# Hybrid attention layer: group B's scores as fp32 quarters of the array, high units turned by row halves, and a new order to the output

## The edit

- Group B's scores are no longer three fp32r matmuls with both heads' queries on a diagonal. Keys and queries are kept in plain fp32 (`kT`, `qb_T`), and each head's scores are a matmul of its own with 64 contraction rows and 64 output rows: a quarter of the array. Two units are made together, so that four such quarters follow each other, one in each quarter of the array. Odd pairs of heads have their two heads swapped in the output (`side`).
- The low parts of the turned keys and queries (`store_turned_lo`) and the zeroing of their diagonal blocks fall away.
- High units are turned in sixteen transposes of 64 rows, one row half after the other, into two banks of PSUM, instead of eight of 128 rows.
- The four low units come first and have a buffer of probabilities each; transposed probabilities have two buffers for either kind.
- The low parts of `WO1` are made by GpSimd instead of VectorE.
- The order on all engines from K7 to the output is new: `scores(2)` lies inside `keys(7)`, turning K7 and the first probabilities inside the last quarter of `own("GB")`, and the output parts 0 to 4 between the last units.

```diff
...
-UNITS = [(0, 0), (1, 0), (2, 0), (0, 1), (3, 0), (1, 1), (2, 1), (3, 1)]
-
-GATE_STEPS = [5, 7, 8, 9]
-Y_STEPS = [7, 9, 10]
+UNITS = [(p, u) for u in range(2) for p in range(NP)]
...
+        kT = place("kT", [P, NT, NK, P], F32, r_h)
...
-        prob_low = [place(f"prob_low{i}", [P, 1, HALF], F32, (r_kv, r_n + 6144)[i]) for i in range(2)]
         prob_high = [place(f"prob_high{i}", [P, 2, HALF], F32, r_kv + 4096 * (1 + i)) for i in range(2)]
-        pT_b = [place(f"pT_b{u}", [P, 4 + 4 * u, P], F32, r_kv + (2048, 12288)[u]) for u in range(2)]
+        pT_high = [place(f"pT_high{i}", [P, 2, NT, CHUNK], F32, (r_kv + 12288, r_n + 2048)[i]) for i in range(2)]
...
-        qb_hi, qb_lo = (place(f"qb_{n}", [P, NP, 2, P], F32R, o_q + o) for n, o in (("hi", 0), ("lo", 4096)))
+        qb_T = place("qb_T", [P, NP, P], F32, o_q)
+        prob_low = [place(f"prob_low{i}", [P, 1, HALF], F32, (r_kv, r_n + 6144, o_q + 2048, o_q + 4096)[i]) for i in range(NP)]
+        pT_low = [place(f"pT_low{i}", [P, 4, P], F32, (r_kv + 2048, o_q + 6144)[i]) for i in range(2)]
...
+        def is_high(m):
+            return UNITS[m][1] == 1
+
+        def side(m, r):
+
+            return half_rows(r ^ UNITS[m][0] % 2)
 
         def prob_b(m):
-            return (prob_high if UNITS[m][1] else prob_low)[kind_no(m) % 2]
-
-        def score_bank(u):
-            return ps[:, 0:2, :] if u else ps[:, 2:3, :]
+            return prob_high[m % 2] if is_high(m) else prob_low[m]
+
+        def score_bank(m):
+            first = (2, 6, 2, 0)[m] if m < NP else 2 * (m % 2)
+            return ps[:, first:first + 1 + UNITS[m][1], :]
+
+        def low_turn_bank(m):
+            return 4 if m == 2 else 5
...
+            for pair in range(4):
+                ks = slice(2 * pair, 2 * pair + 2)
+                pool.wait_ge(s_whi, split_no("WO1", pair))
+                nc.gpsimd.tensor_tensor(w_lo[0][:, ks, :], w_raw[:, ks, :], f32(w_hi[0][:, ks, :]),
+                                        ALU.subtract).then_inc(s_wolo[1], 1)
...
+                elif name == "QB":
+                    act.wait_ge(s_cum, 1)
+                    act.wait_ge(s_toepw, 16)
+                    nc.scalar.activation(qb_T[:, :, :], src, ACT.Copy, scale=G_b).then_inc(s_turned, 1)
+                else:
+                    nc.scalar.copy(kT[:, int(name[1]), 0:NP, :], src).then_inc(s_turned, 1)
...
             split_hi("WO0", range(3))
             square("K7")
             store_turned("K6")
+            split_hi("WO0", [3])
             root("K7")
             nc.scalar.activation(warm, x_r[:, 0:1], ACT.Exp)
             exp_scores(0)
             exp_scores(1)
+            exp_scores(2)
             store_turned("K7")
-            split_hi("WO0", [3])
             store_probs(0)
+            exp_scores(3)
+            store_y_hi(0)
+            split_hi("WO1", [0])
+            store_probs(1)
+            split_hi("WO1", [1])
+            exp_scores(4)
+            store_probs(2)
+            store_probs(3)
+            exp_scores(5)
+            store_probs(4)
+            split_hi("WO1", [2])
             tanh(1, "GB", sig_b)
-            store_y_hi(0)
-            for s in range(2, NH + 3):
-                if 3 <= s < NH + 2:
-                    store_probs(s - 2)
-                if s in GATE_STEPS:
-                    store_gate_T(GATE_STEPS.index(s) + 1)
-                if s < NH:
-                    exp_scores(s)
-                if 4 <= s < 8:
-                    split_hi("WO1", [s - 4])
-                if s in Y_STEPS:
-                    store_y_hi(Y_STEPS.index(s) + 1)
+            exp_scores(6)
+            exp_scores(7)
+            store_probs(5)
+            split_hi("WO1", [3])
+            store_gate_T(1)
+            store_probs(6)
+            store_y_hi(1)
+            store_gate_T(2)
+            store_probs(7)
+            store_y_hi(2)
+            store_gate_T(3)
+            store_gate_T(4)
+            store_y_hi(3)
...
-            def store_turned_lo(name):
-                dve.wait_ge(s_thi, normed_no(name))
-                src = turned_bank(name)
-                if name == "QB":
-                    dve.wait_ge(s_qbz, 2)
-                    for r in range(2):
-                        for u in range(2):
-                            last = nc.vector.scalar_tensor_tensor(
-                                out=qb_lo[half_rows(r), :, u, half_rows(r)], in0=src[half_rows(r), :, half_rows(u)],
-                                scalar=G_b[half_rows(r)], in1=f32(qb_hi[half_rows(r), :, u, half_rows(r)]),
-                                op0=ALU.mult, op1=ALU.subtract)
-                    last.then_inc(s_tlo, 1)
-                else:
-                    t = int(name[1])
-                    nc.vector.tensor_tensor(hT_lo[:, t, 0:NP, :], src, f32(hT_hi[:, t, 0:NP, :]),
-                                            ALU.subtract).then_inc(s_tlo, 1)
...
-            split_out_lo("WO0", range(2))
+            split_out_lo("WO0", [0])
+            bias_scores(2)
+            split_out_lo("WO0", [1])
+            bias_scores(3)
+            split_out_lo("WO0", [2])
             sum_squares("K7")
+            split_out_lo("WO0", [3])
             scaled("K7")
-            store_turned_lo("K6")
-            bias_scores(1)
-            split_out_lo("WO0", [2])
-            store_turned_lo("K7")
-            scale_gate(0)
-            split_out_lo("WO0", [3])
-            scale_gate(1)
+            for m in range(NP):
+                scale_gate(m)
+            store_y_lo(0)
+            bias_scores(4)
+            bias_scores(5)
+            store_probs(4)
+            bias_scores(6)
+            bias_scores(7)
+            store_probs(5)
             set_gates(1, "GB", gate_b)
-            bias_scores(2)
-            store_y_lo(0)
-            for s in range(3, NH + 3):
-
-                if s < NH - 1:
-                    bias_scores(s)
-                if s - 2 < NH and UNITS[s - 2][1]:
-                    store_probs(s - 2)
-                if s == NH - 1:
-                    bias_scores(s)
-                if s <= NH:
-                    scale_gate(s - 1)
-                if s in Y_STEPS:
-                    store_y_lo(Y_STEPS.index(s) + 1)
-                if UNITS[s - 3][1]:
-                    store_weighed(s - 3)
-                if 5 <= s < 9:
-                    split_out_lo("WO1", [s - 5])
+            for m in range(NP, NH):
+                scale_gate(m)
+            store_weighed(4)
+            store_probs(6)
+            store_y_lo(1)
+            store_weighed(5)
+            store_probs(7)
+            store_y_lo(2)
+            store_weighed(6)
+            store_y_lo(3)
+            store_weighed(7)
...
+            def quarter(m, r, half):
+                p, u = UNITS[m]
+                return nc.tensor.matmul(score_bank(m)[side(m, r), half, :], qb_T[half_rows(r), p, half_rows(u)],
+                                        kT[half_rows(r), 4 * half:4 * half + 4, p, :], start=True, stop=True)
+
             def scores(m):
-                p, u = UNITS[m]
-                if before(m) is not None:
-                    pe.wait_ge(s_L, before(m) + 1)
-                elif u:
-                    pe.wait_ge(s_tlo, low_no("K7"))
-                else:
-                    pe.wait_ge(s_tlo, low_no("K3"))
+
+                if m == 0:
+                    pe.wait_ge(s_turned, normed_no("K3"))
                     pe.wait_ge(s_gate, 1)
-                for half in range(1 + u):
-                    tiles = slice(4 * half, 4 * half + 4)
-                    mm = three(score_bank(u)[:, half, :], qb_hi[:, p, u, :], qb_lo[:, p, u, :],
-                               hT_hi[:, tiles, p, :], hT_lo[:, tiles, p, :], True, True)
-                mm.then_inc(s_S, 1)
-
-            def bank_5_read(m):
-                if m == 0:
-                    pe.wait_ge(s_ya, 1)
-                elif UNITS[m - 1][1]:
-                    pe.wait_ge(s_ptd, high_no(m - 1))
-                else:
+                elif m == 2:
+                    pe.wait_ge(s_L, 1)
+                    pe.wait_ge(s_kn, normed_no("K6"))
+                elif m == 4:
+                    pe.wait_ge(s_turned, normed_no("K7"))
+                    pe.wait_ge(s_L, 4)
+                else:
+                    pe.wait_ge(s_L, m)
+                for half in range(1 + UNITS[m][1]):
+                    for n in (m, m + 1):
+                        for r in range(2):
+                            mm = quarter(n, r, half)
+                        if half == UNITS[n][1]:
+                            mm.then_inc(s_S, 1)
...
+            def turn_probs(m):
+                pe.wait_ge(s_E, m + 1)
+                if is_high(m):
                     pe.wait_ge(s_pta, m)
-
-            def turn_probs(m):
-                u = UNITS[m][1]
-                pe.wait_ge(s_E, m + 1)
-                if u and before(m) is not None:
-                    pe.wait_ge(s_pta, before(m) + 1)
```

(174 more changed lines are left out.)

69 lines of the change are left out of this document (23 added, 46 removed).

## What the kernel has to compute

```python
# D_MODEL = SEQ = 1024, HEAD_DIM = 64, 8 heads in each group, fp32 throughout
h = rms_norm(x, norm_gain)
proj = einsum('bsd,de->bse', h, w_in)
qa, ka, va, ga, qb, kb, vb, gb, fb = split(proj, SPLITS)
# group A: sliding window over two chunks of 64, GQA, sinks, relative bias
ya = window_attention(rms_norm(qa), rms_norm(ka), va, sinks, rel_bias_table)
# group B: causal attention over all keys with a forget bias
log_f = log_sigmoid(fb + b_forget); c = cumsum(log_f, axis=1)
s = einsum('bqhd,bshd->bhqs', rms_norm(qb), rms_norm(kb)) / sqrt(64) + c[q] - c[s]
yb = einsum('bhqs,bshd->bqhd', softmax(where(key <= query, s, -1e30)), vb)
y = concatenate([ya * silu(ga), yb * silu(gb)])
x = x + einsum('bse,ed->bsd', y, w_out)
```

## Where the time went without the edit

| | |
|---|---|
| time, median of 3 runs | 182.23 us (182.12 to 182.44) |
| profiled execution, its own time | 183.45 us |
| its span, slowest core (core 1) | 181.7 us (cores: 178.4 to 181.7) |
| TensorE matmul busy | 173.2 us, 95% |
| TensorE weight load busy | 153.0 us, 84% |
| VectorE busy | 123.4 us, 68% |
| ScalarE busy | 110.1 us, 61% |
| GpSimd busy | 28.4 us, 16% |
| granted TensorE clock, mean of core 1 | 0.989 |
| chain that ended last | TensorE 77%, DMA and its queue 17% |

### One profiled run, no edit

One profiled execution on the slowest core, in us unless ns is written; L12 is line 12 of the kernel. 1 busy time (PEld: TensorE's weight loads), 2 busy tenths in 40 slices (PEclk: granted clock), 3 DMA queues, 4 the chain that ended last, 5 costly groups with the idle time before them and its releaser, 6 DMA issues.

```text
span 181.7 us, 3193 instructions; the slowest of 8 cores (178.4 to 181.7 us)
## 1 busy us (share of the span) xinstructions
PE 173.2 (95%) x1206; PEld 153.0 (84%) x1206; DVE 123.4 (68%) x239; ACT 110.1 (61%) x199; POOL 28.4 (16%) x27
## 2 busy tenths in 40 slices
PE   7799999599999999999999999999999999999991
PEld 7799999499999989788788888887888868878890
DVE  0366648867799742795888785999089977958302
ACT  3387758940295466644779799955168679861300
POOL 2910000039300000200000051762032000000000
PEclk9999999789999999999999999999999999999999
DMA  4999999930006096019479984489640652030003
GB/s 81 195 319 264 254 371 324 329 120 5 4 22 211 1 261 204 0 34 350 139 193 249 231 281 129 162 265 366 161 115 6 228 123 108 4 115 4 0 0 117
DMA packets 12590, 28.82 MB, mean 159 GB/s; under 512 B 1336, under 2 KB 4128, under 8 KB 11296
## 3 DMA queue, kind: packets, MB, share of 16 engines
q1 hardware_dynamic: 12576, 28.64, 52.7%
HBM read 28.07 MB, written 0.56 MB: 158 GB/s over the span
## 4 chain that ended last, share of the span: by engine, by line
PE 77%; SPq 10%; DMA 7%; issue 2%; DVE 1%; DVEq 0%; ACT 0%; ACTq 0%
PE ps L1114 18%; PE ps L1116 17%; PE ps L1115 17%; PE ps L1167 14%; DMA xs<-xT_in 7%; PE ps L1110 6%; SPq L324 6%; SPq L356 3%; PE ps L1361 3%; PE ps L1261 1%; PE ps L1180 1%; DVE prob_high L1027 1%; DVE w_raw L1105 1%; PE ps L1284 1%; PE ps L1221 0%
## 5 line engine op out<-in xcount | busy, mean ns | idle before, releaser
L1167 PE MATMUL ps<-vf_hi,hT_hi 128*128 128x256 f32 (+1 forms) x128 | 36.2, 291 | 3.2 <-issue 2.2
L499 ACT CAST w_hi<-w_raw 128x1024 fp32r<-128x1024 f32 (+1 forms) x32 | 30.7, 989 | 12.9 <-DVE x_sq L798 6.8
L1167 PE MATMUL ps<-vf_lo,hT_hi 128*128 128x256 f32 (+1 forms) x128 | 35.9, 288 | 0.0
L1167 PE MATMUL ps<-vf_hi,hT_lo 128*128 128x256 f32 (+1 forms) x128 | 35.9, 288 | 0.0
L804 DVE TENSOR_TENSOR w_lo<-w_raw,w_hi 128x1024 fp32r<-128x1024 f32 (+1 forms) x24 | 27.1, 1172 | 8.0 <-ACT w_hi L499 8.0
L1167 PEld LDWEIGHTS ps<-vf_hi,hT_hi 128*128 128x128 f32 x128 | 24.5, 194 | 3.8 <-issue 2.4
L1114 PE MATMUL ps<-w_hi,hT_hi 128*128 128x512 f32 x64 | 25.5, 399 | 0.0
L1116 PE MATMUL ps<-w_hi,hT_lo 128*128 128x512 f32 x64 | 25.0, 391 | 0.0
L1115 PE MATMUL ps<-w_lo,hT_hi 128*128 128x512 f32 x64 | 24.9, 389 | 0.0
L1167 PEld LDWEIGHTS ps<-vf_lo,hT_hi 128*128 128x128 f32 x128 | 24.5, 194 | 0.2 <-DVE vf_lo L873 0.2
L1167 PEld LDWEIGHTS ps<-vf_hi,hT_lo 128*128 128x128 f32 x128 | 24.4, 194 | 0.0
(11 more groups left out here) (165 smaller groups left out, 343.3 us busy)
## 6 DMA issues: line engine op xcount, KB each, us to landing
w_raw<-w_main_in SPq DMA_DIRECT2D x10, 1024.0 KB, 7.4
w_raw<-w_out_in SPq DMA_DIRECT2D x4, 1024.0 KB, 8.8
xs<-xT_in SPq DMA_DIRECT2D x15, 256.0 KB, 11.8
vf_raw<-w_vf_in SPq DMA_DIRECT2D x8, 260.0 KB, 8.1
h_spare<-c_rows_dram SPq DMA_DIRECT2D x8, 256.0 KB, 9.6
kv_raw<-xqT_in SPq DMA_DIRECT2D x2, 512.0 KB, 13.3
w_raw<-w_sm_in SPq DMA_DIRECT2D x2, 512.0 KB, 4.1
h_spare<-c_rows_dram SPq DMA_DIRECT2D x8, 128.0 KB, 8.7
```

What stands on the lines that cost most here:

```text
L499: nc.scalar.copy(w_hi[SLOT[chunk]][:, ks, 0:c], w_raw[:, ks, 0:c]).then_inc(s_whi, 1)
L1167: mm = nc.tensor.matmul(dst, (hT_hi, hT_hi, hT_lo)[term][:, t, k, :], (vf_hi, vf_lo, vf_hi)[term][:, k, cols_v], start=(k == 0 and term == ...
```

## Timing with the edit

The edit saved 1.4% of the run time.

| | before | after |
|---|---|---|
| time, median | 182.18 us (4 runs, 181.74 to 182.44) | 179.65 us (4 runs, 179.15 to 179.92) |
| ratio after / before | | 0.9862, 95% interval 0.9837 to 0.9886 |
| profiled execution: own time, span | 183.45, 181.7 us | 179.15, 177.4 us |
| first score matmul to last matmul, start to start, all cores | 46.17 to 46.19 us | 43.58 to 43.66 us |

The account below looks back on a forecast made before the run. The prediction took TensorE to bound the kernel where the change acts. Scores 3.3 us plus turns 0.8 us less new waits 1.8 us gave 2.3 us saved, so 179.9 us, range 178.2 to 182.4 us.

Parts of the forecast that it names:

- TensorE bounds the stretch, so its time moves the end: From 144.6 to 177.0 us TensorE is busy 32.16 of 32.4 us; savings there move the end if other engines keep up.
- Four fp32 quarters run side by side if row halves overlap as column halves do: Group B's scores: four quarters of 512 columns take about 0.95 us if row halves overlap; no row shows that they do.
- The prediction's worst case: Scores: fp32 row halves do not overlap, six groups take 10.8 us, turns gain nothing, about 185.5 us; slower given 0.14.
- The scores save 3.3 us: Group B's scores on TensorE: twelve banks at 0.75 us, 9.0 us, become six groups of quarters, 5.7 us.
- The turns save 0.8 us: High units' turns on TensorE: sixteen half-size turns in pairs save 0.2 us for each of four units.
- 1.8 us of new waits: TensorE, low units first: first high scores wait for K7's store, the next for two bias additions; 1.8 us lost.
- VectorE loses the low parts of the keys and of WO1: VectorE no longer makes these low parts; stated without a size and given no term in the sum.

## Afterwards

### Why the prediction was right in its total, and which of its steps were not

The prediction was 179.9 us and the kernel took 179.65 us, against 182.18 us before. The main cause of the 2.5 us is less matmul time on TensorE, which bounds this stretch before and after: the scores as fp32 quarters of the array give 1.94 us, the turns by row halves 0.75 us and the new order, mainly by joining the scores' blocks, 0.98 us; moving WO1's low parts to GpSimd takes 1.00 us of this back. Each was measured on the stretch from the first score matmul to the last matmul, at full clock (46.18 us before, 43.60 us after; medians over the cores):

| part | measured by | gives |
|---|---|---|
| scores as fp32 quarters, four at a time | putting the old form back: 45.54 us | 1.94 us |
| high units turned by row halves | putting eight turns back: 44.35 us | 0.75 us |
| order, buffers, keys' low parts off VectorE | these alone, against before: 45.20 us | 0.98 us |
| WO1's low parts on GpSimd | moving them to VectorE: 42.60 us | -1.00 us |

The four sum to 2.67 us; the stretch fell by 2.58 us.

- **TensorE bounds the stretch, so its time moves the end.** Right. With only two quarters in use at a time, the stretch grew by 5.03 us over the change and the kernel by 5.2 us (184.8 against 179.65 us, the first scaled from its ratio to before). With only the order changed, the stretch was 1.60 us longer than after the whole change and the kernel took 1.28 us more on the same chip.
- **Four fp32 quarters run side by side if row halves overlap as column halves do.** Right, and decisive. With the swap of heads taken out, so that only two quarters differ at a time, two banks took 3.58 us instead of 1.88 us and the kernel 1.46% more than before. The prediction's worst case (row halves not overlapping, six groups in 10.8 us, 185.5 us in all) was thus well drawn: in that kernel the scores took 10.89 us, and it came out at 184.8 us. The Trainium skill's page "TensorE: Matmul & The Clock Gate", section "Why this matters for your kernels", says that tiles small in both rows and columns run at the same time when each lies in its own row group and column group; the trace agrees, here for 64x64 in plain fp32, with 0.94 us a bank for four quarters against 1.79 us for two at a time.
- **The scores save 3.3 us (9.0 to 5.7 us).** Mis-sized. The blocks of scores themselves went from 9.47 to 5.80 us, and 0.37 us of the 9.47 lay behind the last matmul of two low blocks, so the blocks alone fell by 3.30 us, as forecast. But the new form costs its neighbours 0.74 us (projections and turns of low units), which the sum left out: it took a cost from one block, multiplied it, and did not price the borders. And not all of the 3.3 us is due to the form: undone in place, the form is worth 1.94 us, and 0.68 us comes from joining eight blocks to four, which the old form has in the new order too. The two give 2.62 us together.
- **The turns save 0.8 us.** Right: 0.75 us, with 0.64 or 0.65 us for sixteen turns against 0.79 to 1.02 us for eight. The prediction started from 1.03 us, which is a row's length to its modelled end; start to start those eight took 0.87 us.
- **1.8 us of new waits, because all low units come first and the high scores wait for K7's store and for two bias additions.** Wrong, in place and in size. The first high scores began 0.33 us after the start of the matmul ahead of them, as any block of quarters behind an fp32r matmul does here (0.32 us ahead of the second low block), and the second group began straight after the turns. TensorE's waits in the profile are 1.3 us, 0.2 us before: 0.4 us ahead of the first output part, for the last bias, and 0.9 us ahead of the weighing of the sixth unit, which went when WO1's low parts were made by VectorE again.
- **VectorE loses the low parts of the keys and of WO1.** This was put at nothing in the sum, and it held the largest wait. The work on WO1 went to GpSimd, and its subtraction of 2.38 us, with all operands in SBUF, held up a scaling on VectorE whose operands also lie in SBUF: 2.16 us instead of 0.35. The weighing of the sixth unit then came 0.9 us late. With the four subtractions on VectorE the kernel was 1.0 us shorter on TensorE's stretch and its ratio to before was 0.980. The Trainium skill's page "SBUF — State Buffer", section "Who interferes with whom", says that a VectorE instruction with two inputs in SBUF contends with a GpSimd instruction that reads SBUF, and that such contention is an exclusive lock. The trace agrees: that scaling ended 0.16 us after GpSimd's subtraction, while bias additions and copies with an input in PSUM kept their 1.22 to 1.23 and 0.69 us during the other subtractions.

So the total was right in part by luck. The form of the scores and the joining of their blocks gave 2.62 us where 3.3 were forecast, and the turns 0.75 us where 0.8 were. The 1.8 us of waits did not come from where they were expected: the rest of the order gave 0.30 us (0.98 less 0.68), and moving WO1's low parts to GpSimd cost 1.00 us, together -0.7 us in place of -1.8. The two errors, 0.7 us too much gain and 1.1 us too much waiting, nearly cancel.

What stays open: the rest of the order, the buffers and the lighter VectorE were not run apart. That the 1.00 us comes from the last of GpSimd's four subtractions alone is argued from the one long scaling.

### What to carry to other kernels

Where TensorE is full, a group of 64x64 quarters in plain fp32 beats three fp32r matmuls with a half-empty diagonal only if all four quarters are in use at once (0.94 us against 1.37 us for a bank of two units; with two quarters in use 1.79 us). Price a change of matmul form by its borders too, and join blocks of one form. Before moving work to GpSimd, look at which VectorE instructions with SBUF operands will run beside it: here one scaling held for 2.16 us instead of 0.35 us cost more than four subtractions off VectorE gave.

### What the runs showed that was not expected

- The new order with its buffers, with the old matmuls, shortened TensorE's stretch by 0.98 us, though its waits before summed to 0.2 us in the profile: time also lies at the borders of blocks, where the profile counts no idle time.
- A first fp32r matmul behind plain fp32 work runs 0.31 to 0.34 us to the next start instead of 0.23 us (130.38 to 130.72 us in the trace of after). A last fp32r matmul runs 0.32 to 0.33 us ahead of 64x64 quarters, but 0.23 us ahead of 128x128 turns (137.03 to 137.26 us).
- Four turns took 0.36 us where an fp32r matmul follows and 0.58 us where the weighing with 64-column weights follows, and eight turns 0.79 us ahead of an output part and 1.02 us ahead of the weighing: what comes behind a block sets up to 0.2 us of it.
